# Reordering the dense part of a one-core encoder step: x in four row transfers, S5 set-up between evictions, state products early, y products later

### Which function is being tuned?

```python
u = rmsnorm(h, norm1)
xb, xc, xv, xs, ga, gb = split(u @ w_in)          # 3 x 1024, 1024, 2048, 2048 columns
yconv, new_buf = short_conv(xc * xv, conv_buf, conv_w)
ya = (xb * yconv) @ w_conv_out
# S5: 64 groups of 16 channels, a 64-dim complex diagonal state for each group
ab, bb = s5_discretize(lam, log_dt, b)             # Abar, Bbar
s_t = ab * s_{t-1} + bb @ us_t                     # scan over the tokens
ys = Re(c @ s_t) + d_skip * us_t
ys = gelu(ys); ys = ys * sigmoid(ys @ w_glu); yb = ys @ w_ssm_out
h = h + (sigmoid(ga) * ya + sigmoid(gb) * yb) @ w_o
h = h + hier_moe(rmsnorm(h, norm2), ...)           # 32 experts, top 2 of one group of 8
y = rmsnorm(h, final_norm)
```

### Which lines change?

- **x.** Four transfers of whole rows in their natural order (16 meta rows, twice 128 prompt rows, 128 sample rows), all on SyncE's queue between unit 0 and unit 1. dg is a scaled piece of the identity; the reordering to (position, chunk) moves into the two evictions, which read PSUM with a step of 16. A root on ScalarE ahead of everything loads its table.
- **Set-up.** VectorE's parameter steps stand between its evictions k = 3 to 15, with lo(1) and lo(2); ScalarE's exponentials, sines, hi(1) and hi(2) stand between its own. GpSimd computes the second half of B (five operations) and clears two tiles. B's and the start states' transfers are issued behind unit 1, C's behind unit 3.
- **State products.** bu works straight from BT and xs (the copies go), as two halves of four matmuls, each row group in its own bank of four. bu of tiles 0 and 1 stands ahead of the products of units 2 and 3; bu(ft + 2) ahead of units u + 1 and u + 2. C's transpositions follow unit 3.
- **Powers.** A table pw of Abar to the powers 1 to 15 is built between lo(3) and lo(5), and the chunk powers behind it; GpSimd waits for the latter (s5_pow) only ahead of its levels.
- **Correction.** Two parts of eight operations over 8 and 7 positions at once, behind lo(u - 2) and lo(u - 1).
- **y.** At units 11, 17, 22, 28, 34, 39, 45 and 50.
- The first squares of the second norm take 5/8 of the columns, not 3/4 (SQ1).

```diff
@@ tiles
-        dg = at("dg", a_st + D * 4 + NITEM * 16, [P, Q, TQ])
+        dg = at("dg", a_st + D * 4 + NITEM * 16, [P, Q, P])
+        cw = at("cw", a_end, [P, JC * SPF * (NPC - 1)])
+        pw = at("pw", a_end + 2048, [P, 2, L - 1, NST])
-        SQ1 = D * 3 // 4
+        SQ1 = D * 5 // 8
@@ order
-        S5_AT = dict(zip((n_cv + 8, n_cv + 13, n_xb + 2, n_ga, n_ga + 6, n_ga + 11, n_ga + 16, n_ga + 21),
-                         range(KH)))
-
-        PART_AT = {u - 3 + x: (ft, x) for u, ft in S5_AT.items() for x in range(4)}
+        Y_UNITS = (11, 17, 22, 28, 34, 39, 45, 50)
+        Y_AT = dict(zip(Y_UNITS, range(KH)))
+        BU_AT = {u + 1 + c: (ft + 2, c) for u, ft in Y_AT.items() if ft + 2 < KH for c in range(2)}
+
+        PART_AT = {u - 2 + x: (ft, x) for u, ft in Y_AT.items() for x in range(2)}
+        XT = [(L, meta, 0)]
+        XT += [(P, x_prompt[0][i * P:(i + 1) * P, :], L + i * P) for i in range(x_prompt.shape[1] // P)]
+        XT += [(NB * L, x_sample.rearrange("b j d -> (b j) d"), NPC * L)]
@@ sync
                 load(n_xs + 2 * g, w_in_v, 0, g + XS)
+                if g == 0:
+                    for i, (n, src, _) in enumerate(XT):
+                        sp.dma_start(xt[0:n, i, :], src).then_inc(x_in[i], 16)
                 load(n_xs + 2 * g + 1, w_in_v, UK, g + XS)
@@ scalar
-                if isinstance(n, int) and n - 1 in S5_AT:
-                    ft = S5_AT[n - 1]
-                    if ft + 2 < KH:
-                        bu_prepare(ft + 2, ft % 2)
-                        bu_read_(ft + 2, ft % 2)
-                    gelu_act(ft)
+                if isinstance(n, int) and n - 1 in BU_AT:
+                    bu_read_(*BU_AT[n - 1])
+                if isinstance(n, int) and n - 1 in Y_AT:
+                    gelu_act(Y_AT[n - 1])
...
                 act.wait_ge(xtr, k + 1)
-                act.activation(uHL[:, 0, k, :], PS[:, B_X + k % 4, 0:T], ACT.Copy,
+                act.activation(uHL[:, 0, k, :].rearrange("p (j c) -> p j c", j=L),
+                               PS[:, B_X + k % 4, 0:T].rearrange("p (c j) -> p j c", j=L), ACT.Copy,
                                scale=vecs[:, k:k + 1]).then_inc(uh_done, 1)
...
             act.wait_ge(tab_ok, 16)
             for ft in range(2):
-                bu_prepare(ft, ft)
-                bu_read_(ft, ft)
+                for c in range(2):
+                    bu_read_(ft, c)
+                hi(n_xs + 3 + ft)
+            for n in range(n_xs + 5, n_cv + 2):
+                hi(n)
@@ tensor
+            def bu(ft, c):
+
+                pe.wait_ge(dve_read, ft // 2 + 1)
+                pe.wait_ge(ptr_read, batch[0])
                 for s in range(SPF):
+                    ge(pe, bu_read, n_bu[0] - 3)
+                    if s == SPF - 1:
+                        ge(pe, y_read, n_y[0])
+                    pe.matmul(PS[:, B_BU + s, 0:T], BT[32 * s:32 * s + 32, ft, c, :],
+                              xs[32 * s:32 * s + 32, ft, :], start=True, stop=True).then_inc(bu_done, 1)
+                    n_bu[0] += 1
...
+            for ft in range(2):
+                for c in range(2):
+                    bu(ft, c)
+                products(n_xs + 2 + ft, 2, uHL, ft * UK, ft == 0, ft == 1)
@@ vector
-                for j in range(4 * x, min(4 * x + 4, L - 1)):
-                    prev = st[:, par, L - 1, :, :, 0:NPC - 1] if j == 0 else dd
-                    TT(w1, prev, a1, ALU.mult).then_inc(d_cc, 1)
-                    cc.n += 1
-                    cc(TT(w2, prev[:, ::-1], a2, ALU.mult))
-                    cc(TT(dd, w1, w2, ALU.add))
-                    TT(st[:, par, j, :, :, 1:NPC], st[:, par, j, :, :, 1:NPC], dd, ALU.add).then_inc(d_cc, 1)
-                    cc.n += 1
+                for c, (u, v) in enumerate(((re, im), (im, re))):
+                    cur = st[:, par, j0:j1, c, :, 1:NPC]
+                    cc(TT(w, u, ar, ALU.mult))
+                    cc(TT(cur, cur, w, ALU.add))
+                    cc(TT(w, v, ai, ALU.mult))
+                    cc(TT(cur, cur, w, ALU.add if c else ALU.subtract))
...
+            for k in range(KD):
+                dve.wait_ge(uh_done, k + 1)
+                dve.scalar_tensor_tensor(out=uHL[:, 1, k, :].rearrange("p (j c) -> p j c", j=L),
+                                         in0=PS[:, B_X + k % 4, 0:T].rearrange("p (c j) -> p j c", j=L),
+                                         scalar=vecs[:, k:k + 1],
+                                         in1=uHL[:, 0, k, :].bitcast(F32).rearrange("p (j c) -> p j c", j=L),
+                                         op0=ALU.mult, op1=ALU.subtract).then_inc(ul_done, 1)
+                parameters(k)
@@ gpsimd
+            pool.wait_ge(kk_done, 1)
...
+            pool.nop().then_inc(bb_pool, 1)
...
+                    pool.wait_ge(s5_pow, 1)
+                    pool.tensor_copy(cpow[:, :, :, :], AP_[:, :, :, f]).then_inc(cf_done, 1)
```

More of the change, by code:

```diff
@@ L112, in build @@
         inic = sb("inic", [P, 2, SPF, NB])
[L113 to L114 removed]
+        n_loc = 2 * SPF * NCH
+        work = sb("work", [P, max(2 * n_loc, D * 5 // 16)])
         tA, tB = work[:, 0:n_loc], work[:, n_loc:2 * n_loc]
[L116 removed]
         stat = sb("stat", [P, 9, Q])
@@ L912, in x_columns @@
                 ge(pe, ul_done, k - 3)
-                for q in range(Q):
-                    ins = pe.matmul(PS[:, B_X + k % 4, q * TQ:(q + 1) * TQ], xt[0:TQ, q, k * P:(k + 1) * P],
-                                    dg[0:TQ, q, :], start=True, stop=True, skip_group_check=True)
+                for i, (n, _, c0) in enumerate(XT):
+                    ins = pe.matmul(PS[:, B_X + k % 4, c0:c0 + n], xt[0:n, i, k * P:(k + 1) * P],
+                                    dg[0:n, i, 0:n], start=True, stop=True, skip_group_check=True)
                 ins.then_inc(xtr, 1)
@@ L1001, in _ @@
                     transposes([(P * f, crow[:, c, 4 * b + f, :]) for f in range(4)])
-            transposes([(P * (2 * c + m), srow[:, c, m, :]) for c in range(2) for m in range(2)])
             for g in range(2, NH2):
@@ L1005, in _ @@
                 group(n_xs + 2 * g, 2 * (g % 2), uHL)
-            pe.wait_ge(ptr_read, batch[0])
-            pe.wait_ge(ctz, 1)
-            for ft in range(2):
-                bu(ft, ft)
             for i in range(NH2):
@@ L1795, in steps @@
                 k(TT(cur, cur, t2, ALU.add))
+            pool.wait_ge(kk_done, 1)
+            pool.wait_ge(b_in, 32)
+            pool.wait_ge(ctz, 2)
+            B = Own(pool, bbp)
+            B(pool.tensor_tensor(bcj[:, :, :], bnat[:, 0], sm[:, 17, :].unsqueeze(2).to_broadcast([P, NST, NH]),
+                                 ALU.mult))
+            for half in range(2):
+                p = slice(64 * half, 64 * half + 64)
+                B(pool.tensor_tensor(bbd[p, 1, :, NH * half:NH * (half + 1)], bnat[p, 1],
+                                     sm[p, 16, :].unsqueeze(2).to_broadcast([64, NST, NH]), ALU.mult))
+            for half in range(2):
+                p = slice(64 * half, 64 * half + 64)
+                B(pool.tensor_tensor(bbd[p, 1, :, NH * half:NH * (half + 1)], bbd[p, 1, :, NH * half:NH * (half + 1)],
+                                     bcj[p], ALU.add))
+            pool.nop().then_inc(bb_pool, 1)
             pool.wait_ge(s5_par, 1)
```

400 lines of the change are left out of this document (207 added, 193 removed).

### Where does the old version spend its time?

One profiled execution on the slowest core, in us unless ns is written; L12 is line 12 of the kernel. 1 busy time (PEld: TensorE's weight loads), 2 busy tenths in 40 slices (PEclk: granted clock), 3 DMA queues, 4 the chain that ended last, 5 costly groups with the idle time before them and its releaser, 6 DMA issues.

```text
span 1820.8 us, 21983 instructions
## 1 busy us (share of the span) xinstructions
PE 1604.1 (88%) x7764; PEld 1285.2 (71%) x7764; DVE 1002.1 (55%) x1284; ACT 720.8 (40%) x711; POOL 540.4 (30%) x865
## 2 busy tenths in 40 slices
PE   2889978968989889999999999589999999999964
PEld 2887967958779779999999999555454454455421
DVE  2571568669577675533324223476665656566605
ACT  3313222222232212422223333566666666666622
POOL 0004988989779860010000000121111111111100
PEclk9997988979889889999999999789999999999986
DMA  9131323213232333473344344479999999999956
GB/s 210 48 93 48 116 70 116 66 52 93 78 109 70 92 94 116 123 194 115 118 122 152 93 126 137 161 288 393 386 383 367 386 375 379 369 384 378 350 156 169
DMA packets 176026, 344.73 MB, mean 189 GB/s; under 512 B 25850, under 2 KB 129466, under 8 KB 163920
## 3 DMA queue, kind: packets, MB, share of 16 engines
q1 hardware_dynamic: 162864, 320.98, 52.0%
q0 software_dynamic: 5968, 16.61, 2.7%
q10 hardware_dynamic: 7120, 6.20, 1.3%
HBM read 337.28 MB, written 20.64 MB: 197 GB/s over the span
## 4 chain that ended last, share of the span: by engine, by line
PE 45%; DMA 22%; DVE 19%; ACT 5%; issue 5%; POOL 3%; ACTq 0%; POOLq 0%; DVEq 0%; SPq 0%
PE PS L956 34%; DMA mraw_b<-w_up 20%; DVE mLg L1655 4%; DVE spL L1257 3%; ACT mHg L770 3%; PE PS L975 2%; DVE work L1282 2%; DVE st L1283 2%; PE PS L1168 2%; DVE work L1281 2%; PE PS L1148 1%; DVE work L1279 1%; PE PS L985 1%; PE PS L914 1%; DMA yk<-ybuf 1%
## 5 line engine op out<-in xcount | busy, mean ns | idle before, releaser
L956 PE MATMUL PS<-uHL,spH 128*128 128x400 f32 x2496 | 674.0, 352 | 18.1 <-DVE spL L1257 17.1
L956 PEld LDWEIGHTS PS<-uHL,spH 128*128 128x128 f32 x2496 | 473.6, 193 | 29.5 <-DVE spL L1257 16.3
L956 PE MATMUL PS<-uHL,spL 128*128 128x400 f32 x1248 | 438.5, 351 | 0.0
L1257 DVE TENSOR_TENSOR spL<-raw,spH 128x2048 fp32r<-128x2048 f32 x100 | 234.1, 2341 | 352.5 <-ACT spH L563 351.8
L563 ACT ACTIVATE spH<-raw 128x2048 fp32r<-128x2048 f32 x100 | 191.2, 1913 | 471.6 <-PE PS L956 456.1
L1148 PE MATMUL PS<-mHg,xT 128*128 128x512 f32 x512 | 213.1, 416 | 33.6 <-DVE mLg L1655 33.6
L956 PEld LDWEIGHTS PS<-uHL,spL 128*128 128x128 f32 x1248 | 241.7, 194 | 0.1
L1168 PE MATMUL PS<-mraw_b,aT 128*68 128x512 f32 x512 | 228.3, 599 | 2.0 <-ACT aT L783 2.0
L1655 DVE TENSOR_TENSOR mLg<-mraw_b,mHg 128x2048 fp32r<-128x2048 f32 x64 | 146.4, 2292 | 130.7 <-ACT mHg L770 130.7
L1148 PE MATMUL PS<-mLg,xT 128*64 128x512 f32 x512 | 207.8, 406 | 0.0
L1655 DVE TENSOR_TENSOR mLg<-mraw_a,mHg 128x2048 fp32r<-128x2048 f32 x64 | 143.8, 2288 | 63.3 <-ACT mHg L770 63.0
(11 more groups left out here) (297 smaller groups left out, 1673.2 us busy)
## 6 DMA issues: line engine op xcount, KB each, us to landing
raw<-w_in SPq DMA_DIRECT2D x64, 1024.0 KB, 5.7
mraw_b<-w_down SPq DMA_DIRECT2D x64, 1024.0 KB, 11.7
mraw_a<-w_gate SPq DMA_DIRECT2D x32, 1024.0 KB, 11.9
mraw_a<-w_up SPq DMA_DIRECT2D x32, 1024.0 KB, 12.4
mraw_b<-w_gate SPq DMA_DIRECT2D x32, 1024.0 KB, 13.1
mraw_b<-w_up SPq DMA_DIRECT2D x32, 1024.0 KB, 13.2
raw<-w_o SPq DMA_DIRECT2D x16, 1024.0 KB, 5.3
raw<-w_conv_out SPq DMA_DIRECT2D x8, 1024.0 KB, 5.3
```

The source lines that it names most:

```text
L956: ins = pe.matmul(PS[:, b + m, 0:T], PT[w][:, s, k * UW + m * P:k * UW + (m + 1) * P], rhs[:, a, k0 + k, :], start=first and k == 0 and (w ...
L1257: dve.tensor_tensor(spL[:, s, :], raw[:, s, :], spH[:, s, :].bitcast(F32), ALU.subtract).then_inc(lo_done, 1)
```

### How fast was the old version?

| | us |
|---|---|
| median of three runs | 1818.24 |
| lowest, highest | 1817.84, 1822.32 |
| the profiled execution | 1822.73 |
| its span | 1820.8 |
| PE busy, share of the span | 1604.1 (88%) |
| DVE busy | 1002.1 (55%) |
| ACT busy | 720.8 (40%) |
| POOL busy | 540.4 (30%) |

### Did it help?

The kernel now needs 2.3% less time.

| | before | after |
|---|---|---|
| median, four runs each on one chip | 1819.78 us | 1777.49 us |
| ratio, 95% interval | | 0.977 [0.976, 0.979] |
| span of the profiled execution | 1820.8 | 1775.8 |
| scan of GpSimd, first tile to last step | 158.6 to 667.6 | 80.6 to 616.2 |
| last y product | 707.9 | 635.8 |

The change wins 42 us, where 93 were forecast; 1777.5 lies outside the range of 1698 to 1756, and no rival named it.

The account below looks back on a forecast made before the run. GpSimd's scan, its start plus eight tiles, was taken to end the S5 stage: 135 + (476.5 - 54.2) + 8.8 = 566 us, last y 586, unit 53 at 616 instead of 709.4; 1818.2 - 93 = 1725 us, range 1698 to 1756.

Parts of the forecast that it names:

- Start of the x columns: Head: with x ahead of the second weight unit and each square following its own transfer, TensorE starts near 23 us, 12 earlier.
- The first group: First x column group on TensorE: 37.9 us as before, plus 1 us charged for VectorE's set-up between evictions, ending near 62.
- the strided read: Evictions reading PSUM with a step of 16: 0.6 us becomes at most about 0.9; cost 0 to 4 us, taken 0.
- The first tile: GpSimd's scan starts at 75 us; power tables ready at 126, some 9 us of level steps, tile ends at 135.
- Seven tiles and restarts: Rest of GpSimd's scan: earlier tile lengths kept (476.5 - 54.2) plus 8.8 us of restarts, last tile at 566 us.
- The correction: VectorE beside the scan: 16 long operations, 7 us per half; GpSimd loses about what it does now, 6.3 us per tile.
- rival (a): GpSimd stops fully for each correction operation, 10.5 instead of 6.3 us per tile, 29 us in all: 1754 us; chance 0.13.
- From the scan's end to unit 53: After 566 us: correction half, low part and product give last y at 586; three units more put unit 53 at 616.
- TensorE's stall moves from y to the low parts: TensorE's waits on the low parts spL become 30 to 60 us, and those on y nearly none.
- Behind unit 53: The stretch after unit 53 stays unchanged.
- The bound of 2 us per tile: Scan tiles may differ 2 us each either way; with start 10 us either way this gave 1703 to 1748.
- rival (b): The scan gets faster as VectorE has less to do, all tiles at 54.2 us, 43 less: 1682 us; chance 0.09.

Follow-up runs that it names:

- e11: Changed kernel, but the x columns of the 16 meta rows are made from 128 rows of another transfer, so every x matmul has 128 rows: 1772.6 us.
- e4: Changed kernel with y products at their old units and the state products of tiles 0 and 1 behind unit 7 again: 1786.7 us.
- e8: Changed kernel without the correction's arithmetic; its waits, places and the copy of the last states stay: 1739.5 us.
- e5: Changed kernel with the old correction of 60 operations of 128 elements a tile, in the changed kernel's two places: 1827.9 us.
- e1: Changed kernel with the y products at units 16, 21, 26, 32, 38, 43, 48, 53 again, as before the change: 1773.2 us.

### Why was the prediction wrong?

The direction held, and so did the mechanism in its outline (the scan's start plus eight tiles ends the stage); the size did not. The step that failed is the length of the tiles, and with it that the new correction would cost GpSimd about what the old one did. By its own steps, in us of the profiled execution (forecast unit 53 at 616, found at 663.7, 47.7 later):

- **Start of the x columns: 23 forecast, 26.3 found.** The last square still ends at 24.4, since ScalarE waited 3.8 us for VectorE at the first mean of squares: VectorE had waited until 13.8 us for the row of log_dt and then had the low part of unit 0 (2.3 us) in front. The four squares then ran in a row again, where the step had each follow its own transfer. I had looked at x's transfers and the squares and not at what VectorE had queued ahead of the first root.
- **The first group: 37.9 + 1 forecast, 43.1 found.** Not the strided read: the evictions take 0.60 and 0.63 us as before, under the bound of 0.9. Matmuls of 16 and of 128 rows in turn are what takes longer; e11 without them is 7.2 us shorter, and no step or bound named them. The two terms and the set-up up to the first state product make +5.6 us at the scan's start (80.6 for 75).
- **The first tile: 60 forecast (75 to 135), 66.6 found.** The chunk powers end later than the 126 us of that step; GpSimd waits 6.5 us and then needs 2.3 for a copy.
- **Seven tiles and restarts: 431.1 forecast, 469.0 found, +37.9.** This is the step that failed. The tiles of the earlier trace rows were carried over as if their length were the scan's own. It is that of a scan beside the VectorE work of the kernel before: 40 low parts and sixty small operations a tile. In the changed kernel GpSimd executes the same instructions and is busy 36.7 us longer. 27.5 of these are already there in e4, with 42 low parts and no head start; the other 9.2 come with the head start, which lets TensorE run at 0.93 rather than 0.87 and puts 46 low parts into the same eight tiles. By the account above the low parts cost 18 to 21 us more than before; the rest lies with the correction, the copies beside it and the other VectorE work (zp, tmp, gelu: 17.4 instead of 11.2 us), and its sharing is not settled.
- **The correction: its own price about right, what it replaces not.** "About what it loses now: 6.3 us per tile" was the difference of two tiles, the last and the first. e8 measures 5.4 us per tile for the new form, and rival (a)'s full stop of 10.5 didn't come. But the old form did not cost 6.3: the last tile of before has a fifth low part too, and by the account the sixty small operations cost 2.4 to 3.9 us per tile. So the tiles carried over did not hold a correction of 6.3 us each already, and 2 to 15 us of the 37.9 lie here. No run takes the correction out of the kernel before, so this share stays an estimate. What batching buys in front of the next tile's state products (e5, 50 us) the step left out altogether; as batching was kept, this cost the forecast nothing.
- **From the scan's end to unit 53: 50 forecast, 47.5 found.** The 20 us to the last y were right (19.6), and so was the forecast that TensorE's stall moves from y to the low parts (30 to 60 us forecast, 78.8 found); it is larger, as the scan ends 50 us later.
- **Behind unit 53: nothing,** as forecast.

Start 5.6, first tile 6.6, seven tiles 37.9, tail -2.4: 47.7 us. Rival (a) with 1754 had the right sign and a part of the cause, the long operations, but by a full stop that didn't come, and the range, built from it, ended 21 us short. The bound of 2 us per tile was too narrow: measured tiles already varied from 54.2 to 64.3 us by what lay beside them, and the mean tile grew from 59.6 to 65.4. Two smaller slips changed nothing: 586 less 530 is 56 us of stalls, not about 50, and 1698 reaches two thirds of the way to rival (b), not one.

### What carries over to other kernels?

A stage's length read from a trace is its length beside what ran there; when a change lets the neighbours run faster, count their instructions that will now fall into it and price each (here 1.8 us of GpSimd per low part of 2.4 us), and price anew those that change their form: fewer, longer instructions saved VectorE 21 us a tile and saved GpSimd nothing. If an engine that is not TensorE ends the stage, work that depends on its last result goes as late as the buffers allow, and TensorE's independent units ahead of it: moving the y products back, the last by four units, gave 26 us for one line. The first consumer must stay early all the same, or the head start is spent in the first hand-over (e1).

### What did the runs show of the hardware that was not expected?

- A column block of one matmul with 16 rows and three with 128 takes TensorE 1.25 us, four with 128 rows 1.05 (e11) and four with 100 rows 1.03 (before); the first five blocks take 10.6, 6.6 and 8.8 us.
- Small VectorE instructions beside GpSimd's scan fall into step with it (e5): 128-element additions of SBUF tensors take 603 to 611 ns there, while the scan's steps keep 0.52 to 0.61 us, and GpSimd's busy time was lowest in that run (422.2 us).
- PSUM reads with a step of 16 float32 elements cost ScalarE and VectorE nothing: medians of 596 and 634 ns for 400 elements, against 594 and 634 without the step.
